# A transformer layer with 32 experts: the weight ring gets ten places of 2 MB in place of eight

## What was changed

The ring gets ten places. The two new ones lie over buffers that only the attention uses: place 7 holds the transposed queries and keys and the values until the attention's end, place 8 the transposed input and the tables of distances; the output projection's two halves are put into places 6 and 9. The router's transposed input moves into the work area, over buffers of the expert loop, and small tiles are packed (the down bias and the transposed weights of the experts onto partitions 64 to 95, so that a matmul against the identity takes the place of a transpose there). The final norm's gain is now loaded broadcast to all partitions into place 6 by SyncE after the last expert's first up unit is consumed; before, ScalarE's queue loaded one row and GpSimd broadcast it. The loops over experts are unrolled by five, not four.

```diff
-    UNITS = 8
+    UNITS = 10
+    CYCLE = 5
...
         ring = sb("ring", [P, UNITS, UNIT])
-        wout = ring[:, 6:8, :].rearrange("p u (k d) -> p (u k) d", k=4)
+        wout_nsa = ring[:, 6, :].rearrange("p (k d) -> p k d", k=4)
+        wout_moba = ring[:, 9, :].rearrange("p (k d) -> p k d", k=4)
+        mqT, mkT, nqT = (ring[:, 7, i * 1024:(i + 1) * 1024].rearrange("p (a q) -> p a q", a=4) for i in range(3))
+        mv = ring[:, 7, 3072:4096].rearrange("p (n d) -> p n d", n=2)
+        xT = ring[:, 8, 0:2048].rearrange("p (k q) -> p k q", k=KD)
+        tabs = ring[:, 8, 2048:4096].rearrange("p (h q) -> p h q", h=8)
+        gfin = ring[:, 6, 0:D]
...
-        xT = sb("xT", [P, KD, S])
...
+        x2T = work[:, at[0] - 2048:at[0]].rearrange("p (k q) -> p k q", k=KD)
...
-            def load_block(b, c, e, first=False):
+            def load_block(b, c, e):
 
                 for u in range(EXPERT_UNITS):
-                    if first and u == 0:
-                        sp.wait_ge(job_done, job_at["om11"] + 1)
-                    elif first and u == 1:
-                        sp.wait_ge(proj_done, NT)
-                    elif u < 2:
-                        sp.wait_ge(down_used, b * DOWN_UNITS + (u + 1 - 2 * DOWN_UNITS))
+                    if u < 2:
+                        sp.wait_ge(up_used, b * UP_UNITS + (u + 3 - 2 * UP_UNITS))
+                    elif u < 4:
+                        sp.wait_ge(down_used, b * DOWN_UNITS + (u - 1 - 2 * DOWN_UNITS))
                     else:
-                        sp.wait_ge(up_used, b * UP_UNITS + (u - 1 - UP_UNITS))
+                        sp.wait_ge(up_used, b * UP_UNITS + (u - 3 - UP_UNITS))
                     load_unit(e, u, ring[:, unit_at(c, u), :], unit_in[unit_at(c, u)])
 
-            load_block(1, 1, 1, first=True)
-            load_block(2, 2, 2)
-            with sp.Fori(0, (E - 4) // 4) as m:
-                for r in range(4):
-                    load_block(m * 4 + (3 + r), (3 + r) % 4, m * 4 + (3 + r))
-            load_block(E - 1, 3, E - 1)
+            for u in range(EXPERT_UNITS):
+                if u == 0:
+                    sp.wait_ge(job_done, job_at["om11"] + 1)
+                elif u < 3:
+                    sp.wait_ge(pv_done, NSLOT)
+                elif u == 3:
+                    sp.wait_ge(proj_done, NT)
+                else:
+                    sp.wait_ge(up_used, u - 3)
+                load_unit(1, u, ring[:, unit_at(1, u), :], unit_in[unit_at(1, u)])
+            with sp.Fori(0, (E - 2) // CYCLE) as m:
+                for r in range(CYCLE):
+                    load_block(m * CYCLE + (2 + r), (2 + r) % CYCLE, m * CYCLE + (2 + r))
+            sp.wait_ge(up_used, (E - 1) * UP_UNITS + 1)
+            sp.dma_start(gfin, final_norm_g.rearrange("(o d) -> o d", o=1).partition_broadcast(P)
+                         .rearrange("p o d -> p (o d)")).then_inc(gfin_in, 16)
...
-            pool.wait_ge(late_in, 32)
-            pool.partition_broadcast(gfin, gfin[0:1, :], P).then_inc(gfin_ready, 1)
...
-            act.dma_start(bd[0:E, :], b_down[0]).then_inc(late_in, 16)
-            act.dma_start(gfin[0:1, :], final_norm_g.rearrange("(o d) -> o d", o=1)).then_inc(late_in, 16)
+            act.dma_start(bd, b_down[0]).then_inc(late_in, 16)
...
-                t = pe.transpose(ps[0:E, OUT[0][1], P + n * P:P + (n + 1) * P], Wt[:, n, 0:E], ident[:, :])
+                t = pe.matmul(ps[2 * E:3 * E, OUT[0][1], P + n * P:P + (n + 1) * P], Wt[:, n, 0:E], ident[:, :],
+                              start=True, stop=True)
...
-            run(2, 0, 2)
-            with pe.Fori(0, (E - 4) // 4) as m:
-                for r in range(4):
-                    run(m * 4 + (3 + r), m + (3 + r) // 4, (3 + r) % 4)
+            with pe.Fori(0, (E - 3) // CYCLE) as m:
+                for r in range(CYCLE):
+                    run(m * CYCLE + (2 + r), m + (2 + r) // CYCLE, (2 + r) % CYCLE)
+            for b in range(E - 1 - (E - 3) % CYCLE, E - 1):
+                run(b, b // CYCLE, b % CYCLE)
```

More of the change, by code:

```diff
@@ L114, in hybrid_layer @@
         rstd = sb("rstd", [P, 6])
-        w1k = wout[:, 4, :].rearrange("p (c j) -> p c j", j=HD)
-        w1v = wout[:, 5, :].rearrange("p (c j) -> p c j", j=HD)
+        w1k = wout_moba[:, 0, :].rearrange("p (c j) -> p c j", j=HD)
+        w1v = wout_moba[:, 1, :].rearrange("p (c j) -> p c j", j=HD)
         oT = xs[:].rearrange("p n (k q) -> p (n k) q", q=S)
@@ L120, in hybrid_layer @@
         peT = [prmT[:, 16:32], prmT[:, 32:48]]
-        WORK = 13280
+        WORK = 7256
         work = sb("work", [P, WORK])
@@ L135, in carve @@
             return a
-        mqT = carve(1024, 4, 256)
-        mkT = carve(1024, 4, 256)
-        nqT = carve(1024, 4, 256)
         kT = carve(512, 2, 256)
-        mv = carve(1024, 2, 512)
         vn = carve(512, 2, 256)
@@ L144, in hybrid_layer @@
         gtmp = carve(48, 2, 24)
-        tabs = carve(8 * 256, 8, 256)
         dist = carve(256)
@@ L177, in hybrid_layer @@
         hot = carve(8 * 32, 2, 4, 32)
-        hotw = carve(8 * 32, 2, 4, 32)
         tdiff = carve(8, 2, 4)
@@ L186, in hybrid_layer @@
         Wt = carve(66, 2, 33)
-        WT = carve(256)
-        bd = carve(1024)
-        gfin = carve(1024)
+        WT = carve(256)[2 * E:3 * E]
         bup = carve(1024)
+        bd = bup[2 * E:3 * E]
         sel = carve(64)
@@ L238, in hybrid_layer @@
         bup_in = sem("bup_in")
+        gfin_in = sem("gfin_in")
         sel_ready = sem("sel_ready")
@@ L248, in hybrid_layer @@
         iotas_ready = sem("iotas_ready")
-        gfin_ready = sem("gfin_ready")
         prmT_ps = sem("prmT_ps")
@@ L371, in unit_at, with unit_loaded @@
             return (EXPERT_UNITS * c + u) % UNITS
-        def unit_loaded(b4, c, u):
-            return b4 * 48 + 16 * ((EXPERT_UNITS * c + u) // UNITS + 1)
+        def unit_loaded(b5, c, u):
+            return b5 * 48 + 16 * ((EXPERT_UNITS * c + u) // UNITS + 1)
         block = ctx.enter_context(nc.Block())
@@ L425, in _ @@
             for g in range(G):
-                sp.dma_start(wout[g * HD:(g + 1) * HD, 0:4, :],
+                sp.dma_start(wout_nsa[g * HD:(g + 1) * HD],
                              w_out[0, 512 + g * 256:512 + (g + 1) * 256, :].rearrange("(j d) n -> d j n", d=HD))\
@@ L431, in _ @@
                     sp.wait_ge(job_done, job_at["cm1"] + 1)
-                    sp.dma_start(wout[:, 4:8, :], w_out[0, 0:512, :].rearrange("(i p) n -> p i n", p=P))\
+                    sp.dma_start(wout_moba, w_out[0, 0:512, :].rearrange("(i p) n -> p i n", p=P))\
                       .then_inc(wout_in[1], 16)
@@ L701, in _ @@
             act.wait_ge(wT_done, 1)
-            act.activation(WT[0:E, :], ps[0:E, OUT[0][1], 128:384], ACT.Copy).then_inc(wT_read, 1)
+            act.activation(WT, ps[2 * E:3 * E, OUT[0][1], 128:384], ACT.Copy).then_inc(wT_read, 1)
             sigmoid(0)
@@ L842, in project @@
                         pe.wait_ge({4: moba01_read, 5: moba01_read, 6: moba2_read, 7: moba3_read}[k], 1)
-                    t = pe.matmul(dst, oT[:, k, n * P:(n + 1) * P], wout[:, k, half * 512:(half + 1) * 512],
+                    t = pe.matmul(dst, oT[:, k, n * P:(n + 1) * P],
+                                  (wout_nsa if k < 4 else wout_moba)[:, k % 4, half * 512:(half + 1) * 512],
                                   start=(k == k0), stop=(k == k0 + 3))
@@ L929, in route @@
                         pe.wait_ge(xT_ready, 4 + 2 * n + k // 4 + 1)
-                    t = pe.matmul(ps[:, OUT[1][0], n * E:(n + 1) * E], xT[:, k, n * P:(n + 1) * P], wr[:, k, :],
+                    t = pe.matmul(ps[:, OUT[1][0], n * E:(n + 1) * E], x2T[:, k, n * P:(n + 1) * P], wr[:, k, :],
                                   start=(k == 0), stop=(k == KD - 1))
@@ L1018, in combine, with in_ring, run @@
                 t.then_inc(comb_done, 1)
-            def in_ring(b4, c):
+            def in_ring(b5, c):
                 def unit(u):
-                    pe.wait_ge(unit_in[unit_at(c, u)], unit_loaded(b4, c, u))
+                    pe.wait_ge(unit_in[unit_at(c, u)], unit_loaded(b5, c, u))
                     return ring[:, unit_at(c, u), :]
                 return unit
-            def run(b, b4, c):
-                unit = in_ring(b4, c)
+            def run(b, b5, c):
+                unit = in_ring(b5, c)
                 up(b, True, unit)
@@ L1082, in _ @@
             pe.wait_ge(ovi_ready, 1)
-            pe.wait_ge(late_in, 32)
+            pe.wait_ge(late_in, 16)
             for n in range(NT):
                 for h in range(2):
-                    pe.matmul(ps[:, OUT[n][h], :], WT[0:E, n * P:(n + 1) * P], bd[0:E, h * 512:(h + 1) * 512],
+                    pe.matmul(ps[:, OUT[n][h], :], WT[:, n * P:(n + 1) * P], bd[:, h * 512:(h + 1) * 512],
                               start=True, stop=False, skip_group_check=True)
@@ L1092, in _ @@
             down(1, in_ring(0, 1))
-            run(2, 0, 2)
```

(23 more changed lines are left out.)

## What the kernel has to compute

```python
xn = rmsnorm(x, attn_norm_g)
mq, mk, mv, nq, kc, vc, ks, vs, kw, vw, ng = split(xn @ w_in)
o_moba = moba_attention(mq, mk, mv, moba_slopes)               # 8 heads of 64
o_nsa = nsa_attention(nq, kc, vc, ks, vs, kw, vw, ng, ...)     # 8 heads of 64, 2 groups
x = x + concatenate([o_moba, o_nsa]) @ w_out

h = rmsnorm(x, ffn_norm_g)
top_val, top_idx = top_k(h @ w_router + b_router, 4)
wts = softmax(top_val)
# for each expert e and each token that chose it:
a = clamped_swiglu(h @ w_up[e] + b_up[e])       # 1024 x 2048
y = a @ w_down[e] + b_down[e]                   # 1024 x 1024
x = x + sum_of(wts * y)
out = rmsnorm(x, final_norm_g)
```

## Baseline

| what | value |
|---|---|
| time, median of 3 executions | 1117.77 us (1116.02 to 1119.05) |
| span of the profiled execution, first to last instruction | 1114.9 us |
| TensorE matmul busy | 1035.1 us (93%) |
| VectorE, ScalarE, GpSimd busy | 224.7, 151.6, 21.7 us |
| read from HBM, mean rate over the span | 421.18 MB, 379 GB/s |
| chain that ended last, by engine | PE 66%, DMA 28%, DVE 4% |

### Its profile

The page is one execution under the profiler, slowest core; times in us unless marked ns, Lnnn a source line. Parts: engine busy times, 40 slices in busy tenths (PEclk is TensorE's granted clock), DMA queues, the critical chain, the costliest instruction groups (busy, mean ns, idle before and its releaser), DMA issues.

```text
span 1114.9 us, 12998 instructions
## 1 busy us (share of the span) xinstructions
PE 1035.1 (93%) x5067; PEld 405.2 (36%) x5067; DVE 224.7 (20%) x634; ACT 151.6 (14%) x378; POOL 21.7 (2%) x50
## 2 busy tenths in 40 slices
PE   5899997999999999999999999999999999999995
PEld 3686743333333333333333333333333323333331
DVE  2254343211111111111111111111111111111113
ACT  1233331111111111111111111001111000011102
POOL 4011000000000000000000000000000000000000
PEclk9999998899999999999999999999999999999999
DMA  9971524999999999999999999999999999999994
GB/s 271 315 290 42 189 90 160 376 383 428 428 428 426 429 426 430 427 429 430 427 431 426 431 426 430 427 429 429 428 431 426 431 426 430 427 429 431 426 432 193
DMA packets 43841, 422.57 MB, mean 379 GB/s; under 512 B 9045, under 2 KB 13193, under 8 KB 19242
## 3 DMA queue, kind: packets, MB, share of 16 engines
q1 hardware_dynamic: 43608, 421.85, 91.2%
q10 hardware_dynamic: 210, 0.40, 0.1%
HBM read 421.18 MB, written 1.05 MB: 379 GB/s over the span
## 4 chain that ended last, share of the span: by engine, by line
PE 66%; DMA 28%; DVE 4%; issue 1%; ACT 1%; DVEq 0%; SPq 0%; POOL 0%; POOLq 0%
DMA ring<-in_w_up_dram 28%; PE ps L975 26%; PE ps L1002 15%; PE ps L766 4%; PE ps L941 4%; PE ps L1014 4%; PE ps L843 2%; PE ps L958 2%; PE ps L773 2%; PE ps L794 1%; DVE work L1369 1%; PE ps L948 1%; DVE work L1389 1%; PE ps L868 1%; PE ps L984 1%
## 5 line engine op out<-in xcount | busy, mean ns | idle before, releaser
L975 PE MATMUL ps<-ring,work 128*64 128x512 f32 x2048 | 454.4, 595 | 25.1 <-DMA ring<-in_w_up_dram 22.8
L975 PEld LDWEIGHTS ps<-ring,work 128*64 128x64 f32 x2048 | 141.0, 137 | 335.7 <-issue 278.3
L1002 PE MATMUL ps<-ring,work 128*64 128x512 f32 x1024 | 228.7, 599 | 21.9 <-DVE work L1389 21.9
L1378 DVE TENSOR_SCALAR work<-ps 128x512 f32<-128x512 f32 x32 | 22.1, 691 | 669.5 <-PE ps L975 669.5
L1002 PEld LDWEIGHTS ps<-ring,work 128*64 128x64 f32 x1024 | 71.6, 138 | 158.5 <-issue 135.8
L679 ACT ACTIVATE work<-work 128x512 f32<-128x512 f32 x32 | 20.2, 632 | 475.9 <-DVE work L1378 475.9
L1014 PE MATMUL ps<-work 64*128 64x512 f32 x256 | 63.6, 614 | 0.7 <-ACT work L691 0.7
L941 PE MATMUL ps<-xs,work 128*64 128x512 f32 x256 | 62.2, 608 | 1.2 <-DVE work L1355 1.2
L691 ACT ACTIVATE work<-ps 128x512 f32<-128x512 f32 x32 | 19.1, 597 | 238.6 <-PE ps L1002 238.6
L766 PE MATMUL ps<-xT,ring 128*128 128x256 f32 x192 | 42.5, 380 | 0.0
L766 PEld LDWEIGHTS ps<-xT,ring 128*128 128x128 f32 x192 | 36.0, 190 | 5.0 <-issue 0.4
(11 more groups left out here) (214 smaller groups left out, 494.2 us busy)
## 6 DMA issues: line engine op xcount, KB each, us to landing
ring<-in_w_up_dram SPq DMA_DIRECT2D x128, 2048.0 KB, 30.9
ring<-in_w_down_dram SPq DMA_DIRECT2D x64, 2048.0 KB, 35.2
ring<-in_w_in_dram SPq DMA_DIRECT2D x8, 1024.0 KB, 9.7
ring<-in_w_out_dram SPq DMA_DIRECT2D x2, 1024.0 KB, 12.8
ring<-in_w_out_dram SPq DMA_DIRECT2D x1, 2048.0 KB, 7.7
ring<-in_w_in_dram SPq DMA_DIRECT2D x2, 768.0 KB, 10.5
xt<-in_x_dram SPq DMA_DIRECT2D x2, 512.0 KB, 3.9
ring<-in_w_in_dram SPq DMA_DIRECT2D x4, 256.0 KB, 7.9
```

Source lines behind the costliest of these rows:

```text
L975: t = pe.matmul(UP[h * 64:h * 64 + 64, a, :], xgT[:, k, :], w[:, j * 2 * F + c * 512:j * 2 * F + (c + 1) * 512], start=False, stop=(k == K ...
L1002: t = pe.matmul(ps[h * 64:(h + 1) * 64, XG, :], aT[:, j, u * 64:u * 64 + 64], w[:, j * D + h * 512:j * D + (h + 1) * 512], start=(u == 0 a ...
```

## A guess before measuring

The prediction took the weight stream at 428 GB/s to bound the kernel from about 250 us; two units loaded earlier gave 1117.8 - 9.8 = 1108.0 us, with 1104.5 to 1112.5 us expected 8 times in 10.

## On the chip

Faster: a run takes 1.0% less time than it did.

With ten places the kernel takes 1105.76 us (median of four executions, 1104.34 to 1107.75) against 1118.28 us before (four executions, 1116.02 to 1119.05): the ratio is 0.9895, with a 95% interval of 0.9879 to 0.9911, so 12.5 us less, 10.0 to 13.5 by the interval. The profiled execution took 1107.75 us, with a span of 1105.7 us, and is the slowest of the four; its span is 9.2 us under the span of before.

What follows compares the result with a forecast made beforehand.

Steps and rivals of the forecast that it cites:

- the main mechanism: From about 250 us: the weight stream sets the pace at 428 GB/s, so the end follows the last weight.
- the final gain's broadcast: At the tail: this 0.5 MB load queues behind the last weight and isn't needed until the last step.
- the ring, 9.8 us foretold: Ahead of the first up-projection: four units of expert 1 can start, not two; 4.19 MB more, 9.8 us at 428 GB/s.
- the whole 9.8 us should arrive: At the end: TensorE catches up two or three experts later and still waits for weights, so all 9.8 us are gained.
- The reason that was wrong: the idle time at 160 to 190 us: While the router runs: the stream's idle time holds the two additional units, 9.8 us; later gaps stay where they are.
- TensorE's own pace: Up-projections with full buffers: 154 matmuls in 60 us, some 25 us per expert, against the stream's 29.4.
- The route to slower: Before routing: up-bias load served behind additional units, first up-projection 14.7 us later, end at 1122.7 us; slower by over 0.3%: 0.05.

## Afterwards

### Why the prediction was right, and where it wasn't

The forecast of 1108.0 us, with a range of 1104.5 to 1112.5, held the 1105.76 us that was measured, and the direction was right. So was the main mechanism: the end follows the last weight, and two more places let the stream be two units further ahead of TensorE when it last stands still. The sum was not: it had one term of 9.8 us, and the 12.5 us that were measured have two causes, about half each. That the number fell close is in part luck: some 6 us were left out, and by the medians the ring fell short of its 9.8 us by 3 to 4.

**The term that was left out: GpSimd's broadcast, some 6 us.** The prediction spoke of the final gain's broadcast only as a load in the tail, and of GpSimd not at all. With eight places and the broadcast taken off GpSimd the kernel took 1111.76 us, 6.3 us less than the 1118.07 us before; with ten places and a broadcast of 128 values put back it took 1111.50 us, 5.7 us more than the 1105.76 us after, with a wide spread (1107.27 to 1113.07). The path is visible: in the programs with a broadcast GpSimd stands 8.7 and 8.9 us ahead of its second instruction, which finishes the identity matrix; without one, 0.23 us. TensorE's first transposes of x then start at 13.3 and 13.5 us or at 7.9 to 8.5 us, and in the program before the chain that ended last starts with that wait. With eight places and no broadcast the lead was kept to the end: 5.4 us at the first transposes (13.29 - 7.90), 6.6 at the third up-projection (247.48 - 240.85), 6.4 at the end of the span (1114.9 - 1108.5). The row of 8.71 us with "issue" was in the trace before, on an engine that is busy for 2% of the span, and no term of the sum took it up. The Trainium skill, GPSIMD Engine Reference, section Instruction dispatch, says that the first call to a freshly loaded kernel of this engine pays about 6 us more, with no instruction in the profile that shows it. The traces agree in kind, with waits of 8.7 and 9.2 us in the program before (at the start and ahead of the broadcast), and 8.9 and 6.3 us in the ten-place program with the broadcast, so longer ones. That the waits are such a first call is not shown.

**The term that was too large: the ring, 9.8 us foretold.** Two places are 4.19 MB, at 428 GB/s 9.8 us, and the prediction's argument is borne out: the gap at 240 to 250 us is there before and after, and behind it the stream has two units less to move. The step that failed is that "the whole 9.8 us should arrive". The medians give 6.0 us (1111.76 - 1105.76, both without the broadcast) and 6.6 us (1118.07 - 1111.50, both with it). In the profiles the ring's part can be followed from the third expert's up-projection, which starts right behind that gap. Before it starts at 247.48 us:

```profile
247.48 13.95 PE L975 MATMUL ps<-ring,work 128*64 128x512 f32 x64
```

after at 246.06 us:

```profile
246.06 13.95 PE L981 MATMUL ps<-ring,work 128*64 128x512 f32 x64
```

with eight places and no broadcast at 240.85 us:

```profile
240.85 13.95 PE L975 MATMUL ps<-ring,work 128*64 128x512 f32 x64
```

and with ten places, early loads and the waits of eight places at 245.77 us:

```profile
245.77 13.95 PE L979 MATMUL ps<-ring,work 128*64 128x512 f32 x64
```

From there to the end of the span it is 867.4 us before (1114.90 - 247.48), 867.6 us with eight places and no broadcast (1108.50 - 240.85) and 868.5 us with ten places and the waits of eight (1114.26 - 245.77), but 859.7 us after (1105.74 - 246.06). So against the kernel before the ring is worth 7.7 us in these profiles, and not 9.8.

Nearly all of the 9.8 us was there until shortly before the end. To the up-projection of the thirty-first of the 32 experts it is 800.3 us before (1047.80 - 247.48), 800.5 us with eight places and no broadcast (1041.38 - 240.85), 800.6 us with ten places and the waits of eight (1046.34 - 245.77), and 790.8 us after (1036.84 - 246.06): 9.5 to 9.8 us less. Then one expert takes longer. The up-projections of the last two experts and the last up unit between them, before:

```profile
1047.80 10.88 PE L975 MATMUL ps<-ring,work 128*64 128x512 f32 x48
1059.92 3.65 PE L975 MATMUL ps<-ring,work 128*64 128x512 f32 x16 [1.24 <-DMA ring<-in_w_up_dram]
...
1077.24 10.80 PE L975 MATMUL ps<-ring,work 128*64 128x512 f32 x48
```

and after:

```profile
1036.84 3.65 PE L981 MATMUL ps<-ring,work 128*64 128x512 f32 x16
...
1050.46 3.65 PE L981 MATMUL ps<-ring,work 128*64 128x512 f32 x16 [1.24 <-DMA ring<-in_w_up_dram]
...
1067.71 10.89 PE L981 MATMUL ps<-ring,work 128*64 128x512 f32 x48
```

The last unit releases TensorE 12.1 us after the up-projection's start before and 13.6 us after, and the thirty-first expert takes 29.4 us (1077.24 - 1047.80) and 30.9 us (1067.71 - 1036.84). The stream is no slower in it, as the stretches show (busy time by engine, then the granted clock, the DMA share and GB/s), before:

```profile
1047.80:1077.24 29.44, 27.31 (x134) 9.15 (x130) 4.21 (x8) 2.85 (x6) 0.00 (x0) 1.00 1.01 430
```

and after:

```profile
1036.84:1067.71 30.87, 27.53 (x134) 9.00 (x131) 4.21 (x8) 2.85 (x6) 0.00 (x0) 1.00 1.01 430
```

At 430 GB/s the 1.4 us are 0.6 MB more in the same expert's time, so bytes of units further behind seem to have come ahead of the unit that TensorE needed. Another 0.4 us goes behind the last up-projection's start (37.66 us to the end before, 38.03 after). TensorE waits for a load's whole count of 16 on its semaphore, so if the DMA engines were further out of step with each other, a unit would be complete later at the same mean rate. The Trainium skill, DMA: Bandwidth & Descriptors, section Two DMAs through the same engine are not ordered, states that nothing orders DMAs across the 16 engines. The equal rate fits that; what puts the engines out of step was not tried. The greater depth of the ring can't be all of it: with the waits of eight places, where the stream is no further ahead than before, the thirty-first expert still took 30.3 us. All four programs with ten places have one such expert, the thirtieth or the thirty-first, of 30.3 to 30.9 us, and the two with eight places have none. The four also share the loops unrolled by five, and their profiles list four or five transfers of instructions of 16 KB at 960 to 1090 us, where the two with eight places list none. Whether those hold up the weights stays open.

**The reason that was wrong: the idle time at 160 to 190 us.** The prediction had the gain come from two units that are loaded into it. They are loaded there, but that isn't what the time shows to pay. With ten places and these units held back until after the first consumed unit the kernel took 1106.45 us, 0.7 us over the kernel after, a difference within the spread of the executions; with the units loaded early and all later loads held to the waits of eight places it took 1113.58 us, 7.8 us more. What pays is how far the stream may be ahead of TensorE at its last standstill, near 243 us: there a full ring of ten has two units more in it than a full ring of eight. With the units held back the stream doesn't stand still there at all, since it is still filling the ring. The early loads may still be worth something: behind the third up-projection the profile with the units held back needs 862.6 us, 2.9 us more than the kernel after (859.7 us); but the kernel after reached that point 4.3 us later (246.06 us against 241.74), having run its first up-projection at a lower granted clock.

**The pace that was misread.** The prediction took 154 matmuls in 60 us for TensorE's own pace, some 25 us per expert, and had TensorE catch up with the stream two or three experts later than before. The starts of the up-projections give 27.5 us per expert, and the first wait for a weight load comes five experts later, in the twentieth and not in the fifteenth. At 29.4 - 27.5 = 1.9 us per expert, a lead of 9.8 us lasts for about five. No term of the sum rests on this.

**What else was said.** The route to slower, an up-bias load that is held up by the additional units, didn't come about: the load landed in 10.3 us, not 8.0, and no row of TensorE waits for it. The profile's 9.2 us, against 12.5 us of the medians, comes from which executions were profiled: the span of before, 1114.9 us, is at the fast end of nine others (1113.5 to 1118.7), and the one of after is the slowest of four. In it the first up-projection took 16.42 us against 13.95, with the granted clock at 0.57 and 0.75 at 170 to 190 us (0.75 and 0.91 before), so that of the 4.8 us that it was ahead at the first transposes 1.4 us were left at the third up-projection (247.48 - 246.06). With eight places and no broadcast 6.6 us were left there. So a single profile doesn't give the size of GpSimd's part; the medians are the better measure of it.

### What to carry to other kernels

When a stream of weights sets the pace, count how far it may run ahead of its consumer at the last moment when it stands still: each place more at that moment is worth its bytes over the rate, less what is lost in delivery (here 6 to 8 us of 9.8), and starting the loads earlier is worth nothing if the ring fills up later anyway (here 1113.58 us with early loads and the waits of eight places, 1111.76 us with neither early loads nor the room). Read the whole diff for what it takes from idle engines: an instruction of another kind, late in the program, can cost its engine a wait at the program's start, and a chain that begins there can carry the loss to the end (here some 6 us). Look at the first 15 us of a trace for waits that end on "issue", on every engine. And read the pace of a loop from the starts of one step in successive rounds, not from the instructions that fall into a window of about two rounds.

### What the runs showed of the hardware

A broadcast across partitions on GpSimd, at 172 and 177 us into the program, went with a wait of 8.7 to 8.9 us ahead of an ordinary select at the kernel's second GpSimd instruction, and with one of 6.3 to 9.2 us ahead of the broadcast itself. Both programs that hold one show it (eight and ten places), and all four without one show 0.23 us at the start. What the engine does in these waits was not shown: in the first 12 us the profiles list only the kernel's own loads on the DMA queues, with the broadcast and without it.
